# Reciprocal roots and softmax denominators through Ln and Exp on ScalarE in an eight-core decoder layer

## The edit

The square root becomes a logarithm of the same scaled and biased sum, and the reciprocal becomes exp(-0.5 x) of it on ScalarE; this is done for the width norms and for the norms of q and k. The attention's denominator is log(sum + sink), with the sink as the bias of each of two logarithms of 128 columns, and exp(-x) of both in one instruction. The addition of the sink and the reciprocal on VectorE go away there. The denominator of the sample group stays as it was.

```diff
--- before.py
+++ after.py
@@ -490,11 +490,11 @@
             S.add("pe", lambda e, i=i: e.matmul(bank(bk, n=n), lhsT=ones_s[:, :], rhs=acc[i] if parts > 1 else acc,
                                                 start=(i == 0), stop=(i == parts - 1)),
                   reads=keys + [("ones_s",)], writes=[psk(bk)])
-        S.add("act", lambda e: e.activation(out=rs, in_=bank(bk, n=n), func=AF.Sqrt, scale=1.0 / D, bias=EPS),
+        S.add("act", lambda e: e.activation(out=rs, in_=bank(bk, n=n), func=AF.Ln, scale=1.0 / D, bias=EPS),
               reads=[psk(bk)], writes=[rkey])
 
     def recip(rs, rkey, bk, n):
-        S.add("dve", lambda e: e.reciprocal(out=bank(bk, n=n), in_=rs), reads=[rkey], writes=[psk(bk)])
+        S.add("act", lambda e: e.activation(out=bank(bk, n=n), in_=rs, func=AF.Exp, scale=-0.5), reads=[rkey], writes=[psk(bk)])
 
     def scale(x, xkeys, k, a, b, bk, gi):
         S.add("dve", lambda e: e.scalar_tensor_tensor(
@@ -907,12 +907,13 @@
         c, k0 = kst[t]
         S.add("dve", lambda e: e.tensor_reduce(out=stat[:, c:c + 4], in_=ksq.rearrange("p (h d) -> p h d", d=64), op=ALU.add, axis=AX.X),
               reads=[("ksq",)], writes=[k0])
-        S.add("act", lambda e: e.activation(out=stat[:, c + 4:c + 8], in_=stat[:, c:c + 4], func=AF.Sqrt, scale=1.0 / 64, bias=EPS),
+        S.add("act", lambda e: e.activation(out=stat[:, c + 4:c + 8], in_=stat[:, c:c + 4], func=AF.Ln, scale=1.0 / 64, bias=EPS),
+              reads=[k0], writes=[k0])
+        S.add("act", lambda e: e.activation(out=stat[:, c + 8:c + 12], in_=stat[:, c + 4:c + 8], func=AF.Exp, scale=-0.5),
               reads=[k0], writes=[k0])
 
     def k_c(t):
         c, k0 = kst[t]
-        S.add("dve", lambda e: e.reciprocal(out=stat[:, c + 8:c + 12], in_=stat[:, c + 4:c + 8]), reads=[k0], writes=[k0])
         S.add("dve", lambda e: e.tensor_tensor(
             out=kt1.rearrange("p (h d) -> p h d", d=64), in0=bank(KB(t), n=256).rearrange("p (h d) -> p h d", d=64),
             in1=stat[:, c + 8:c + 12].unsqueeze(2).broadcast_to([128, 4, 64]), op=ALU.mult),
@@ -972,12 +973,13 @@
         c, k0 = qst[t]
         S.add("dve", lambda e: e.tensor_reduce(out=stat[:, c:c + 16], in_=sqb.rearrange("p (h d) -> p h d", d=64), op=ALU.add, axis=AX.X),
               reads=[("sqb",)], writes=[k0])
-        S.add("act", lambda e: e.activation(out=stat[:, c + 16:c + 32], in_=stat[:, c:c + 16], func=AF.Sqrt, scale=1.0, bias=64.0 * EPS),
+        S.add("act", lambda e: e.activation(out=stat[:, c + 16:c + 32], in_=stat[:, c:c + 16], func=AF.Ln, scale=1.0, bias=64.0 * EPS),
+              reads=[k0], writes=[k0])
+        S.add("act", lambda e: e.activation(out=stat[:, c + 32:c + 48], in_=stat[:, c + 16:c + 32], func=AF.Exp, scale=-0.5),
               reads=[k0], writes=[k0])
 
     def q_c(t):
         c, k0 = qst[t]
-        S.add("dve", lambda e: e.reciprocal(out=stat[:, c + 32:c + 48], in_=stat[:, c + 16:c + 32]), reads=[k0], writes=[k0])
         q0 = ps[:, 0:1024].rearrange("p (h d) -> p h d", d=64)
         qn = Qn.rearrange("p (h d) -> p h d", d=64)
         rq = stat[:, c + 32:c + 48].unsqueeze(2).broadcast_to([128, 16, 64])
@@ -1049,11 +1051,13 @@
                     bank(5, rows=64, r0=hf * 64, n=256, c0=256), lhsT=lw[:, :],
                     rhs=PT[:, e_i, hf, kb * 256:(kb + 1) * 256], start=(kb == 0), stop=(kb == 1)),
                     reads=[("ones",), ("hvones",), ("PT", e_i, hf)], writes=[psk(5)])
-        S.add("dve", lambda e: e.tensor_tensor(
-            out=dtmp[:, e_i, :].rearrange("p (g q) -> p g q", g=2), in0=bank(5, n=256, c0=256).rearrange("p (g q) -> p g q", g=2),
-            in1=est[:, 2 * kvh:2 * kvh + 2].unsqueeze(2).broadcast_to([128, 2, 128]), op=ALU.add),
-            reads=[psk(5), ("est",)], writes=[("dtmp", e_i)])
-        S.add("dve", lambda e: e.reciprocal(out=dtmp[:, e_i, :], in_=dtmp[:, e_i, :]), reads=[("dtmp", e_i)], writes=[("dtmp", e_i)])
+        for g2 in range(2):
+            S.add("act", lambda e, g2=g2: e.activation(
+                out=dtmp[:, e_i, 128 * g2:128 * g2 + 128], in_=bank(5, n=128, c0=256 + 128 * g2), func=AF.Ln,
+                scale=1.0, bias=est[:, 2 * kvh + g2:2 * kvh + g2 + 1]),
+                reads=[psk(5), ("est",)], writes=[("dtmp", e_i)])
+        S.add("act", lambda e: e.activation(out=dtmp[:, e_i, :], in_=dtmp[:, e_i, :], func=AF.Exp, scale=-1.0),
+              reads=[("dtmp", e_i)], writes=[("dtmp", e_i)])
         m0 = 128 * (t - 1)
         S.add("dve", lambda e: e.tensor_tensor(
             out=AT[:, 2 * kvh:2 * kvh + 2, m0:m0 + 128], in0=bank(5, n=256).rearrange("p (g q) -> p g q", q=128),
```

## The computation

```python
def rms_norm(x, g):
    return x * rsqrt(mean(x * x, -1) + 1e-6) * g

x = x + 0.5 * (silu(h @ w_gate) * (h @ w_up)) @ w_down     # h = rms_norm(x); width 2048, inner 5504
q, k = rms_norm(q, q_g) / 8, rms_norm(k, k_g)              # per head of 64; 16 query heads, 4 key heads
s = q @ k.T - slope * dist                                 # window of 128 behind each query, masked
p = exp(s) / (sum(exp(s)) + exp(sink))                     # a learned sink per head
x = x + (sigmoid(gc) * conv_out + sigmoid(ga) * (p @ v @ w_attn_out)) @ w_o
x = x + 0.5 * SwiGLU(rms_norm(x))
```

## Where the time went without the edit

| | us |
|---|---|
| median of 3 timed runs (lowest to highest) | 2856.94 (2825.38 to 3285.43) |
| profiled execution, its own time | 2824.45 |
| span of its slowest core | 2822.7 |
| TensorE busy (share of the span) | 2743.9 (97%) |
| VectorE busy | 1112.1 (39%) |
| ScalarE busy | 387.4 (14%) |
| GpSimd busy | 277.9 (10%) |
| TensorE busy in 1200 to 1300 us | 95.35 of 100 |
| VectorE, ScalarE busy in the same 100 us | 70.82, 36.18 |

### One profiled run, no edit

The page is one execution under the profiler, slowest core; times in us unless marked ns, Lnnn a source line. Parts: engine busy times, 40 slices in busy tenths (PEclk is TensorE's granted clock), DMA queues, the critical chain, the costliest instruction groups (busy, mean ns, idle before and its releaser), DMA issues.

```text
span 2822.7 us, 47977 instructions; the slowest of 8 cores (2818.3 to 2822.7 us)
## 1 busy us (share of the span) xinstructions
PE 2743.9 (97%) x18310; PEld 1736.5 (62%) x18310; DVE 1112.1 (39%) x2113; ACT 387.4 (14%) x697; POOL 277.9 (10%) x335
## 2 busy tenths in 40 slices
PE   5999999999999999999899999999999999999998
PEld 5765666666565644555566666666666666666665
DVE  5513441344134447676621111254224443234443
ACT  4110000000000033333311111120000000000000
POOL 2000000000000042111111111330000000000000
PEclk9999999999999999999999999999999999999999
DMA  9654435442534347221574444545544444544323
GB/s 219 113 84 67 67 54 83 68 71 50 88 63 80 64 112 152 41 46 29 88 159 69 68 82 76 107 73 94 88 76 75 75 68 68 90 75 75 65 49 124
DMA packets 62195, 232.54 MB, mean 82 GB/s; under 512 B 6418, under 2 KB 31442, under 8 KB 47220
## 3 DMA queue, kind: packets, MB, share of 16 engines
q0 software_dynamic: 32016, 188.75, 40.7%
q1 hardware_dynamic: 28964, 40.47, 4.8%
q10 hardware_dynamic: 992, 0.25, 0.0%
HBM read 400.50 MB, written 19.73 MB: 149 GB/s over the span
## 4 chain that ended last, share of the span: by engine, by line
PE 92%; DVE 3%; POOL 2%; issue 1%; DMA 1%; ACT 0%; SPq 0%; DVEq 0%; POOLq 0%; ACTq 0%
PE ps L532 45%; PE ps L556 22%; PE ps L1245 8%; PE ps L839 4%; PE ps L1280 4%; PE ps L1252 4%; PE ps L884 3%; POOL RA L732 2%; DMA X<-xin 1%; DVE X L1056 1%; PE ps L490 0%; PE ps L1041 0%; PE ps L1020 0%; DVE RA L811 0%; DVE hT L500 0%
## 5 line engine op out<-in xcount | busy, mean ns | idle before, releaser
L532 PE MATMUL ps<-hT,RA 128*128 128x384 bf16 (+6 forms) x8640 | 1298.6, 313 | 9.7 <-DMA RA<-w_up 7.5
L532 PEld LDWEIGHTS ps<-hT,RA 128*128 128x128 bf16 x8640 | 830.7, 98 | 473.9 <-issue 13.6
L556 PE MATMUL ps<-RA 128*128 128x384 bf16 (+3 forms) x4128 | 650.0, 320 | 4.2 <-DVE X L562 2.5
L562 DVE SCALAR_TENSOR_TENSOR X<-ps,X 128x384 f32<-128x384 f32 (+3 forms) x1056 | 561.3, 540 | 83.8 <-DVE X L562 20.1
L537 DVE TENSOR_TENSOR RA<-RA,ps 128x384 bf16<-128x384 f32 (+6 forms) x270 | 140.3, 520 | 1104.1 <-PE ps L532 1085.4
L556 PEld LDWEIGHTS ps<-RA 128*128 128x128 bf16 x4128 | 401.6, 98 | 248.7 <-issue 12.4
L535 ACT ACTIVATE RA<-ps 128x384 f32<-128x384 f32 (+6 forms) x270 | 125.0, 464 | 1666.2 <-PE ps L532 1663.9
L839 PE MATMUL ps<-hT,RA 128*128 128x384 bf16 (+1 forms) x1152 | 188.5, 320 | 15.0 <-DVE RA L849 6.1
L1255 DVE TENSOR_TENSOR EX<-RA,ps 128x384 f32<-128x384 f32 (+1 forms) x96 | 50.0, 521 | 292.8 <-PE ps L1252 292.7
L839 PEld LDWEIGHTS ps<-hT,RA 128*128 128x128 bf16 x1152 | 110.6, 100 | 81.3 <-issue 26.6
L450 POOL DMA_DIRECT2D RA<-w_up x86 | 45.8, 532 | 1155.5 <-PE ps L532 989.3
(11 more groups left out here) (155 smaller groups left out, 1134.3 us busy)
## 6 DMA issues: line engine op xcount, KB each, us to landing
RA<-w_up POOLq DMA_DIRECT2D x86, 1024.0 KB, 9.3
RA<-w_dn POOLq DMA_DIRECT2D x20, 2048.0 KB, 16.5
RA<-w_gate POOLq DMA_DIRECT2D x10, 1536.0 KB, 13.2
RA<-w_conv POOLq DMA_DIRECT2D x8, 1536.0 KB, 12.6
EX<-w_gate POOLq DMA_DIRECT2D x6, 1536.0 KB, 12.9
X<-xsp SPq DMA_DIRECT2D x16, 528.0 KB, 15.4
RA<-w_o POOLq DMA_DIRECT2D x12, 512.0 KB, 11.2
yT<-X SPq DMA_DIRECT2D x16, 384.0 KB, 5.4
```

The source lines that it names most:

```text
L532: S.add("pe", lambda e, part=part, bk=bk, k=k: e.matmul(bank(bk, n=n), lhsT=W[:, part, k, :], rhs=hT[:, k, a:b], start=(k == 0), stop=(k = ...
L556: S.add("pe", lambda e, cl=cl: e.matmul(bank(bk, n=n), lhsT=W[:, cl, d * 128:(d + 1) * 128], rhs=actT[fi][:, cl, o:o + n], start=(cl == 0) ...
L562: S.add("dve", lambda e: e.scalar_tensor_tensor(out=xv, in0=bank(bk, n=n), scalar=0.5, in1=xv, op0=ALU.mult, op1=ALU.add), reads=[psk(bk)] ...
```

## Timing with the edit

Run time went down by 0.7%.

The changed kernel takes 2808.47 us in the median of 19 runs (lowest 2804.74), the kernel before 2846.2 us in 19 runs (lowest 2820.34). The ratio is 0.993 with a 95% interval of 0.990 to 0.9959, so faster by 0.4 to 1.0%. The span of the slowest core falls from 2822.7 to 2803.8 us.

What follows compares the result with a forecast made beforehand. TensorE, busy for 97% of the span, was taken to bound the kernel. From the profiled 2824 us, about 10 us in the attention stage and 3 us at the norms gave some 2811; with upward scatter 2820 us, range 2800 to 2858.

Steps and rivals of the forecast that it cites:

- the 56 us of reciprocals: Attention stage: 32 reciprocals of the denominators at 1.75 us each, to be taken off VectorE.
- half to two thirds of the 17.5 us of waits, about 10 us: Attention stage: share of TensorE's waits for VectorE to be won; not all, since convolution work stays on VectorE's queue.
- The three named waits: Attention stage: TensorE's largest waits for VectorE, 6.1, 5.8 and 5.6 us, 17.5 us together.
- something that would also vanish: Square root's table loads of 1.28 us between exponentials, 15 and 8 in two groups; most vanish if logarithm and exponential share a table.
- The estimate of 1.1 us for a head's denominators: ScalarE, attention stage: 0.28 x 2 for two logarithms and at most 0.55 for the exponential, 36 us in all.
- The slower side: Attention stage: logarithm and exponential in different tables, 64 more loads of 1.28 us, ending at about 2907 us; slower by over 2%: 4%.
- full exposure: Attention stage: all 64 added table loads of 1.28 us reach TensorE and add 82 us.
- The term of the attention stage: About 10 us to be won from TensorE's waits for VectorE in the attention stage.
- that of the width norms: Start and two later norms: each piece gets its scale 0.7 us or more sooner; perhaps 3 us reaches TensorE.
- The likeliest time, 2820: Whole kernel: 2820 us, set above some 2811 us because timed runs scatter upward from 2825 us.

## Review

### Why the prediction was right, and where it was not

**The main cause.** The attention stage fell from 298.3 to 281.0 us, and two parts of the change make that together, neither of them alone. Taking the 29 loads of ScalarE's table out of the stage, and nothing else, gave 6.7 us (the root formed as exp(0.5 ln x), every reciprocal left on VectorE). Moving only the attention's denominators from VectorE to ScalarE gave 3.8 us (294.5). Both together gave 16.8 us (281.5), and moving the small reciprocals of the q and k norms as well 0.5 more, which is within the scatter of the cores. So 6.3 us of the gain exist only when both are done: with the square roots kept, seven of the loads of 1.28 us moved straight ahead of a denominator's logarithms, and VectorE waited 8 us longer for the denominators than in the changed kernel. That these seven loads are the whole of the 6.3 us is argued from the rows, not shown.

**Where it acts.** The prediction said that TensorE bounds the kernel, and that only its idle time behind VectorE in the attention stage is to be won. This is right. VectorE works strictly in order there: convolution products, masks and the attention's products share one queue, and TensorE waits for whatever stands behind a long instruction. With a reciprocal of 1.75 us put back into that queue for each head, its result unused, the stage grew by 28.5 us, from 281.0 to 309.5. But the prediction counted the 56 us of reciprocals as taken off the queue, and most of that came back as waiting: ahead of the heads' products the queue was held for 112 us before and for 97 us after, now by VectorE's wait for ScalarE.

**The size in that stage: too small.** The step that was mis-sized is "half to two thirds of the 17.5 us of waits, about 10 us". The three named waits did fall by 9.4 us, to 8.1, but the stage by 17.3 us on the mean of the cores. TensorE's idle time in the stage fell by 11.9 us (19.3 to 7.4), more than the named waits because two small ones that the sum had left out, 3.1 us for a product of VectorE and a copy of ScalarE in the convolution, are gone too. The other 5.3 us are TensorE's own instructions running shorter. On the core whose rows were read, the stage had 17.7 us at the lower level of the granted clock before (1.2 GHz) and 6.7 us after, and the lower level had set in at the end of two pauses of 2.96 and 3.8 us that are gone. The prediction had no term for the clock. Waits of TensorE are not the full price of its pauses.

**The cause behind that size: in the wrong order.** The prediction put the 56 us of reciprocals on VectorE first and told of the table loads as something that would also vanish, without giving them a term. Alone, the loads are worth 6.7 us and the denominators 3.8 us; each on top of the other, the loads are worth 13.0 us and the denominators 10.1 us. That most loads would go if logarithm and exponential live in one table was right: 29 became none in the stage. The Trainium skill, "ScalarE: Activation LUTs", section "Table sets: the hidden batching unit", states that one set holds both exp and ln while sqrt has its own set; the trace agrees, with no load between the two. The Trainium skill, "ScalarE: Activation LUTs", section "What ACT_TABLE_LOAD costs", gives the load about 1283 ns, and the loads measure 1283 ns here; it adds a drain of about 1380 ns for some 2.7 us a switch. The trace does not show that drain: with two loads added for each head, ScalarE stood idle for 1.2 us in all ahead of the 64 loads and for under 1 us behind them. The measurement decides, and a switch cost 1.3 us.

**The width norms: nothing.** The prediction gave 3 us to them, as each scale comes 0.7 us or more sooner (an exponential of 0.28 us for a reciprocal of 0.96). The point where the projection of keys and values begins moved from 1073.8 to 1072.5 us, but in the run that kept the old width norms and moved only the denominators it stands at 1072.3, and with only the q and k norms changed at 1071.9. Over the eight profiled kernels, four with each kind of width norm, the mean is 1072.9 us for both. So that term is zero within the scatter. TensorE's waits of the first 100 us are before the norm, not behind it: 15.4 us for VectorE's partial sums, 8.4 for GpSimd's, 8.0 for the first weights, against 15.3, 8.1 and 7.5 before.

**The cost on ScalarE.** The estimate of 1.1 us for a head's denominators was right (1.16 us), partly by luck: two logarithms took 0.74 us and not 0.56, and the exponential 0.42 us and not 0.55. The slower side, two table loads for each head, did not come about; two loads added for each head lengthened the stage by 53.9 us instead of the 82 that full exposure would give, with the timed ratio at 1.0158. ScalarE stands idle for more than half of this stage (busy 119 of 281 us) and is still not free: VectorE waits in order for what it makes.

**The total.** From the profiled 2824 us the sum gave 2811, 13 less; the span fell by 18.9 us, the ratio of the timed runs is 0.993. The term of the attention stage was 7 us short and that of the width norms 3 us too much, so two errors partly cancel in the sum; another 5.0 us of the 18.9 are the shorter end of the run on this one core, which no term covers, and ahead of the stage it lost 2.2 us. The likeliest time, 2820, lay above the measured 2808.47 also because it allowed for upward scatter.

### What to carry to other kernels

Count table loads as instructions of their own when a root is mixed with exponentials: forming the root by logarithm and exponential took 29 of them out of one stage, and was worth more there than moving the long reciprocals, alone (6.7 against 3.8 us) or on top of it (13.0 against 10.1). Price work moved off an engine by how much sooner that engine's queue comes free, not by its sum: 70 us of work went and 55 us of waiting came, and the other way round a useless reciprocal of 1.75 us for each head cost half of its time at TensorE. Look at the granted clock as well as at the waits, since 5.3 of the 17.3 us were shorter matmuls. And look for pairs: two changes whose single gains are 6.7 and 3.8 us can give 16.8 us together, when the one decides what stands ahead of the other.

### What the runs showed of the hardware

A logarithm of 128x128 with its bias taken per partition from a tile takes 372 ns, where the width norm's of the same shape, with a constant bias, takes 277. The Trainium skill, "ScalarE: Activation LUTs", section "What ACT_TABLE_LOAD costs", gives about 93 ns for each such operand of 128x1; the trace agrees with 95 here. The exponential takes 417 ns for twice the width, so most of a logarithm's time does not depend on the width. Two logarithms for a denominator carry that part twice, where the addition on VectorE took both query groups in one instruction of 0.42 us.
